# Rows behind the output projection normalised and routed one tile ahead of the old order, and the expert output's gate row loaded from ScalarE's queue

**Profiler page.** How to read it: one execution, slowest core, us unless ns; L and a number is a source line. 1 busy time by engine, 2 the same in 40 slices (tenths; PEclk the granted TensorE clock), 3 DMA queues, 4 the chain that set the end, 5 groups by cost and what they waited for, 6 DMA issues and landing times.

```text
span 1665.4 us, 32498 instructions
## 1 busy us (share of the span) xinstructions
PE 1491.0 (90%) x12731; PEld 1053.0 (63%) x12731; DVE 830.0 (50%) x1192; ACT 433.9 (26%) x804; POOL 532.5 (32%) x458
## 2 busy tenths in 40 slices
PE   4899999999989999999998995589699788979984
PEld 3677786777767887887886884345355444535541
DVE  4655534555563324354215756256356545545555
ACT  4555533444551112002002210011111111112112
POOL 2522233333424333242321210144244333424434
PEclk9899999999999999999999996789799989989997
DMA  9660012222204333352124325959999999999988
GB/s 337 167 219 26 26 54 74 63 72 67 66 25 134 120 101 109 112 163 59 50 76 158 99 88 213 406 195 401 404 401 401 401 404 401 401 403 357 401 331 303
DMA packets 175742, 345.05 MB, mean 207 GB/s; under 512 B 28072, under 2 KB 96352, under 8 KB 175664
## 3 DMA queue, kind: packets, MB, share of 16 engines
q1 hardware_dynamic: 147264, 289.51, 47.0%
q0 software_dynamic: 19680, 37.65, 6.5%
q10 hardware_dynamic: 8720, 16.80, 3.3%
HBM read 311.41 MB, written 32.39 MB: 206 GB/s over the span
## 4 chain that ended last, share of the span: by engine, by line
PE 74%; DMA 13%; DVE 6%; issue 3%; ACT 1%; POOL 1%; SPq 1%; ACTq 0%; POOLq 0%; DVEq 0%
PE ps L814 28%; PE ps L1068 14%; DMA w_exp<-in_w_exp_up 8%; PE ps L1078 7%; PE ps L980 7%; PE ps L1005 5%; DMA ada_g<-in_ada_w 2%; PE ps L878 2%; PE ps L851 2%; DMA ada<-in_ada_w 2%; PE ps L1052 2%; PE ps L939 1%; PE ps L904 1%; PE ps L950 1%; DVE br_lo L1564 1%
## 5 line engine op out<-in xcount | busy, mean ns | idle before, releaser
L1068 PE MATMUL ps<-w_exp,xT 128*32 128x256 f32 x4992 | 298.6, 393 | 46.2 <-DMA w_exp<-in_w_exp_up 39.3
L814 PE MATMUL ps<-u_hi,w_hi 128*128 128x512 f32 x768 | 310.1, 404 | 5.9 <-DVE u_lo L1469 5.7
L814 PE MATMUL ps<-u_hi,w_lo 128*128 128x512 f32 x768 | 301.6, 393 | 0.0
L814 PE MATMUL ps<-u_lo,w_hi 128*128 128x512 f32 x768 | 301.5, 393 | 0.0
L1068 PEld LDWEIGHTS ps<-w_exp,xT 128*32 128x32 f32 x4992 | 159.1, 113 | 154.4 <-issue 60.7
L617 POOL CAST w_hi<-w_raw 128x1024 fp32r<-128x1024 f32 x48 | 62.7, 1306 | 381.3 <-PE ps L814 231.2
L1794 DVE COPY w_down<-w_exp 128x4096 f32<-128x4096 f32 x78 | 179.9, 2306 | 0.0
L814 PEld LDWEIGHTS ps<-u_hi,w_hi 128*128 128x128 f32 x768 | 146.1, 190 | 44.3 <-issue 9.2
L1078 PE MATMUL ps<-w_down,actT 128*32 128x256 f32 x2496 | 153.1, 386 | 17.6 <-DVE w_down L1794 17.6
L814 PEld LDWEIGHTS ps<-u_hi,w_lo 128*128 128x128 f32 x768 | 145.7, 190 | 31.4
L814 PEld LDWEIGHTS ps<-u_lo,w_hi 128*128 128x128 f32 x768 | 146.1, 190 | 29.8 <-issue 1.0
(11 more groups left out here) (280 smaller groups left out, 2129.6 us busy)
## 6 DMA issues: line engine op xcount, KB each, us to landing
w_exp<-in_w_exp_gate SPq DMA_DIRECT2D x32, 2048.0 KB, 26.4
w_exp<-in_w_exp_up SPq DMA_DIRECT2D x32, 2048.0 KB, 26.7
w_exp<-in_w_exp_down SPq DMA_DIRECT2D x32, 2048.0 KB, 26.6
ada_g<-in_ada_w ACTq DMA_DIRECT2D x32, 512.0 KB, 3.7
w_raw<-in_w_in SPq DMA_DIRECT2D x24, 512.0 KB, 4.1
w_raw<-in_w_branch_gate SPq DMA_DIRECT2D x24, 512.0 KB, 4.0
d_y<-yb POOLq DMA_DIRECT2D x78, 128.0 KB, 7.9
bias<-d_table SPq DMA_DIRECT2D x48, 192.0 KB
```

The source lines that it names most:

```text
L814: ins = pe.matmul(ps[:, 5 + h, :], a[par][:, kc, :], b[:, kc, HF[h]], start=(n == 1), stop=(n == MM))
L1068: last = pe.matmul(ps[CAP * n:CAP * (n + 1), 2, 0:QT], x, w[n // 2][:, off:off + QT], start=(kc == 0), stop=(kc == KC - 1))
```

**Old kernel.**

| | us |
|---|---|
| time, median of 3 runs | 1671.27 (1670.78 to 1672.66) |
| span of the profiled execution | 1665.4 |
| TensorE busy | 1491.0 (90%) |
| VectorE busy | 830.0 (50%) |
| GpSimd busy | 532.5 (32%) |
| ScalarE busy | 433.9 (26%) |
| chain that ended last: TensorE | 74% of the span |
| chain that ended last: DMA | 13% of the span |

**Task.**

```python
x  = x + gt_mix[:, None, :] * (merged @ w_out[l])          # output projection
u2 = modulate(rmsnorm(x, norm_ffn_g[l]), sh_ffn, sc_ffn)   # h * (1 + scale) + shift
x  = x + gt_ffn[:, None, :] * moe_ffn(u2, w_router, router_bias, w_gate, w_up, w_down)
return rmsnorm(x, final_g)

# inside moe_ffn: 32 experts in 8 groups of 4, d_expert 512
scores = sigmoid(u2 @ w_router)
# best group by the sum of its two best biased scores, then the two best experts in it
h = silu(x_block @ w_gate[e]) * (x_block @ w_up[e]);  y = h @ w_down[e]
# y of each token's two experts, weighted by normalised scores, is added up
```

**Modification.** In the old order TensorE ran the transposition of tile t's rows two tiles behind its projection and the router three tiles behind; in the new order they run one and two tiles behind, and the router stands between the two halves of a tile. VectorE normalises a tile between the two halves of the next. The factor `x1 * sc_row` is taken ahead of the root, so that one scalar_tensor_tensor remains behind it; ScalarE's squares go to a buffer of their own (squares2) in place of u2. The copy of the transposed rows out of PSUM is divided between VectorE (lower half) and ScalarE (upper half). On SyncE's queue the store of the last x1 tile goes ahead of the first expert's weights, and the store of the last u2 tile is issued from ScalarE. The eight loads of gate_q and gate_qb are issued from ScalarE behind the sigmoid; gate_qb lies at another place in SBUF.

```diff
+        squares2 = at("squares2", 80, [P, D])
-        gate_qb = at("gate_qb", 200, [P, QT])
+        gate_qb = at("gate_qb", 201, [P, QT])
...
 # SyncE
-            for t in range(TT):
-                if t == TT - 1:
-                    sp.wait_ge(mo_ps, 2 * TT)
-                    sp.dma_start(before[:], k_before).then_inc(ld_rt, 16)
-                    for g in range(NG):
-                        src = router_bias[EPG * group_at(g):EPG * group_at(g) + EPG].partition_broadcast(P)
-                        sp.dma_start(rbias[:, EPG * g:EPG * (g + 1)], src).then_inc(ld_rt, 16)
-                    for w in "gud":
-                        load_expert(0, w)
+            for t in range(TT - 1):
                 sp.wait_ge(u2_ready, t + 1)
                 sp.dma_start(u2_d[:, t, :], u2[:, t, :]).then_inc(st_rows, 16)
                 sp.dma_start(d_x1[:, t, :], x1[:, t, :]).then_inc(st_rows, 16)
+            sp.wait_ge(mo_ps, 2 * TT)
+            sp.dma_start(before[:], k_before).then_inc(ld_rt, 16)
+            for g in range(NG):
+                src = router_bias[EPG * group_at(g):EPG * group_at(g) + EPG].partition_broadcast(P)
+                sp.dma_start(rbias[:, EPG * g:EPG * (g + 1)], src).then_inc(ld_rt, 16)
+            sp.wait_ge(x1_half, 2 * TT)
+            sp.dma_start(d_x1[:, TT - 1, :], x1[:, TT - 1, :]).then_inc(st_rows, 16)
+            for w in "gud":
+                load_expert(0, w)
+            sp.wait_ge(u2_ready, TT)
             for w in "gud":
                 load_expert(1, w)
             sp.wait_ge(st_rows, 32 * TT)
...
-            def load_gate(dst, row):
-                for q in range(4):
-                    sp.dma_start(dst[CAP * q:CAP * (q + 1), :], row[QT * q:QT * (q + 1)].partition_broadcast(CAP)).then_inc(ld_gmix, 16)
-
-            sp.wait_ge(ro_ps, TT)
-            load_gate(gate_q, d_mod[3])
-            sp.wait_ge(tok_ready4, 1)
-            load_gate(gate_qb, ada_b[0, 5 * D:6 * D])
...
 # TensorE: mix_half(t, h), router(t), normed_features(t) hold the old bodies; the new order:
+            for t in range(TT):
+                mix_half(t, 0)
+                if t >= 2:
+                    router(t - 2)
+                mix_half(t, 1)
+                if t >= 1:
+                    normed_features(t - 1)
+            router(TT - 2)
+            normed_features(TT - 1)
+            router(TT - 1)
 # and the old order:
-            for t in range(TT + 3):
-                if t < TT:
-                    for h in range(2):
...
-                if t >= 3:
-                    pe.wait_ge(u2T_ready, t - 2)
...
-                if 2 <= t <= TT + 1:
-                    pe.wait_ge(u2_ready, t - 1)
...
 # ScalarE
+            def upper_features(t):
+
+                sc.wait_ge(x2t_ps, t + 1)
+                sc.activation(u2T[:, 4:8, :].rearrange("p a b -> p (a b)"), ps[:, 5, :], ACT.Copy).then_inc(u2T_ready, 1)
+
             for t in range(TT):
+                if t:
+                    upper_features(t - 1)
+                sc.wait_ge(x1_half, 2 * t + 2)
+                ch(sc.activation(squares2[:], x1[:, t, :], ACT.Square, accum_out=ms2[:, t:t + 1]))
+                sc.activation(rstd2[:, t:t + 1], ms2[:, t:t + 1], ACT.Sqrt, scale=1.0 / D, bias=eps[:]).then_inc(root2, 1)
                 if t + 2 < TT:
                     merged_hi(t + 2)
-                sc.wait_ge(x1_half, 2 * t + 2)
-                ch(sc.activation(u2[:, t, :], x1[:, t, :], ACT.Square, accum_out=ms2[:, t:t + 1]))
-                sc.activation(rstd2[:, t:t + 1], ms2[:, t:t + 1], ACT.Sqrt, scale=1.0 / D, bias=eps[:]).then_inc(root2, 1)
+            sc.wait_ge(u2_ready, TT)
+            sc.dma_start(u2_d[:, TT - 1, :], u2[:, TT - 1, :]).then_inc(st_rows, 16)
+            upper_features(TT - 1)
             sc.wait_ge(ro_ps, TT)
             sc.activation(dd["score"][:].rearrange("p a b -> p (a b)"), ps[:, 6, 0:TT * NE], ACT.Sigmoid).then_inc(score_ready, 1)
+            for dst, row in ((gate_q, d_mod[3]), (gate_qb, ada_b[0, 5 * D:6 * D])):
+                for q in range(4):
+                    sc.dma_start(dst[CAP * q:CAP * (q + 1), :], row[QT * q:QT * (q + 1)].partition_broadcast(CAP)).then_inc(ld_gmix, 16)
...
 # VectorE
-                if 1 <= t <= TT:
-                    m = t - 1
-                    dve.wait_ge(root2, m + 1)
-                    ch(dve.reciprocal(ms2[:, m:m + 1], rstd2[:, m:m + 1]))
-                    ch(dve.scalar_tensor_tensor(u2[:, m, :], x1[:, m, :], ms2[:, m:m + 1], sc_row[:], MUL, MUL))
-                    dve.tensor_tensor(u2[:, m, :], u2[:, m, :], sh_row[:], ADD).then_inc(u2_ready, 1)
-                if t >= 2:
-                    dve.wait_ge(x2t_ps, t - 1)
-                    dve.tensor_copy(u2T[:].rearrange("p a b -> p (a b)"), ps[:, 4:6, :].rearrange("p a b -> p (a b)")).then_inc(u2T_ready, 1)
...
+            def normed(m):
+
+                dve.wait_ge(root2, m + 1)
+                ch(dve.reciprocal(ms2[:, m:m + 1], rstd2[:, m:m + 1]))
+                dve.scalar_tensor_tensor(u2[:, m, :], u2[:, m, :], ms2[:, m:m + 1], sh_row[:], MUL, ADD).then_inc(u2_ready, 1)
+
+            def lower_features(m):
+
+                dve.wait_ge(x2t_ps, m + 1)
+                dve.tensor_copy(u2T[:, 0:4, :].rearrange("p a b -> p (a b)"), ps[:, 4, :]).then_inc(u2T_ready, 1)
+
+            for t in range(TT):
+                dve.wait_ge(ld_x[t], 32)
+                mix_half(t, 0)
+                if t:
+                    normed(t - 1)
+                mix_half(t, 1)
+                if t:
+                    lower_features(t - 1)
+                ch(dve.tensor_tensor(u2[:, t, :], x1[:, t, :], sc_row[:], MUL))
+            normed(TT - 1)
+            lower_features(TT - 1)
```

More of the change, by code:

```diff
@@ new lines, in mix_half @@
+            def mix_half(t, h):
+                q = 2 * t + h
+                if h == 0:
+                    pe.wait_ge(m_ready, t + 1)
+                if q >= 4:
+                    pe.wait_ge(x1_half, q - 3)
+                n = 0
+                for kc in range(KC):
+                    if t == 0 and kc % 2 == 0:
+                        pe.wait_ge(wo_ready, WO_PIECES * h + kc // 2 + 1)
+                    for a, b in ((m_hi, wo_hi), (m_hi, wo_lo), (m_lo, wo_hi)):
+                        n += 1
+                        last = pe.matmul(ps[:, q % 4, :], a[t % 2][:, kc, :], b[h][:, kc, :], start=(n == 1), stop=(n == MM))
+                last.then_inc(mo_ps, 1)
@@ new lines, in router, with normed_features @@
+            def router(t):
+                pe.wait_ge(u2T_ready, 2 * t + 2)
+                if t == 0:
+                    pe.wait_ge(ld_wr, 16 * NG)
+                for kc in range(KC):
+                    last = pe.matmul(ps[:, 6, t * NE:(t + 1) * NE], u2T[:, kc, :], wr[:, kc, :], start=(kc == 0), stop=(kc == KC - 1))
+                last.then_inc(ro_ps, 1)
+            def normed_features(t):
+                pe.wait_ge(u2_ready, t + 1)
+                v = u2[:, t, :].rearrange("p (q c) -> p c q", c=KC)
+                for kc in range(KC):
+                    last = pe.transpose(ps[:, 4 + kc // 4, (kc % 4) * P:(kc % 4 + 1) * P], v[:, kc, :], ident[:])
+                last.then_inc(x2t_ps, 1)
@@ new lines, in mix_half @@
+            def mix_half(t, h):
+                dve.wait_ge(mo_ps, 2 * t + h + 1)
+                ch(dve.tensor_tensor(mixed[:], ps[:, (2 * t + h) % 4, :], gmix[:, HF[h]], MUL))
+                dve.tensor_tensor(x1[:, t, HF[h]], x1[:, t, HF[h]], mixed[:], ADD).then_inc(x1_half, 1)
+                dve.wait_ge(x1_half, 2 * t + h + 1)
+            def normed(m):
+                dve.wait_ge(root2, m + 1)
+                ch(dve.reciprocal(ms2[:, m:m + 1], rstd2[:, m:m + 1]))
+                dve.scalar_tensor_tensor(u2[:, m, :], u2[:, m, :], ms2[:, m:m + 1], sh_row[:], MUL, ADD).then_inc(u2_ready, 1)
```

**Predicted.** The prediction took two serial stretches with TensorE nearly idle, the projection's tail and the expert loop's start, as the bound; savings of 3 and 17 us summed to 20, giving 1651 us, between 1645 and 1660.

**Effect.** The kernel now needs 1.1% less time.

The changed kernel takes 1648.79 us (median; 1644.18 to 1654.95) and the kernel before, timed beside it, 1671.03 (1664.77 to 1672.66). The medians lie 22.2 us apart. The ratio over all runs is 0.9886 with a 95% interval of 0.9864 to 0.9909, which makes 19 us (15 to 23).

What follows compares the result with a forecast made beforehand.

Steps and rivals of the forecast that it cites:

- The projection ends later: Output projection: two more router groups and one more group of transpositions ahead of its last product, 4.4 us.
- The tail behind the last product shrinks from 21.8 to 11.7 us: From the projection's last product to the router's sigmoid: 6.7 us for the last round, about 5 for mixing and normalising.
- TensorE waits 2.5 us early in the projection for the first normalised rows: Early output projection: TensorE waits an estimated 2.5 us for normalised rows, so 3 us of the tail's 5.7 remain.
- The stop for the gate row costs 17 us: Start of the expert loop: the whole stop costs an estimated 17 us; loads issued 40 us earlier land in time.
- Both gains reach the end, since the weight stream idled: Expert loop: the weight stream idled at 56 GB/s, buffers full; an earlier first block frees them earlier, so both gains count.
- The sum of 20 us, 3 and 17 (1651): Whole kernel: 3 us from the tail plus 17 us from the gate row, 20 us faster, 1651 us.
- The loads on ScalarE's queue crawl behind the expert weights: Slower case: gather and gate wait as long as before, projection ends 7 us later, 1678 us; slower had chance 0.04.

**Why the kernel became faster, and where the prediction was right and wrong.**

The main cause is the gate row, by which every expert output is multiplied. In the kernel before, its eight small loads stood on SyncE's queue behind the first eleven weight loads of 2 MB. They were issued only from 1066.17 us on, as SyncE's timeline shows (start, us), and landed shortly before 1086.7, when these weights had drained:

```profile
1060.63 5.50 SPq L540 DMA_DIRECT2D w_exp<-in_w_exp_up  x1
1066.17 6.46 SPq L564 DMA_DIRECT2D gate_q<-d_mod  x4
1072.68 1.82 SPq L564 DMA_DIRECT2D gate_qb<-in_ada_b  x4
1104.71 0.40 SPq L540 DMA_DIRECT2D w_exp<-in_w_exp_down  x1
```

GpSimd waited 25.40 us for them, no expert output could be multiplied, and the gate and up products of the third and the fourth block (a block is 32 token rows of one expert) started 22.9 us apart instead of 6.2. The eleven weight buffers stayed full in the meantime, so the weight stream stood still: the DMA moved 40 to 55 GB/s in three slices of 7.5 us, where it otherwise moves about 400. With only these loads moved to ScalarE's queue the end came 17.4 us earlier, counted from the first product of the output projection (timed: 11 to 27 us faster); with only the new order of the rows 4.1 us; with both 22.7 and 23.0 us in two traces. The times bear out the gate row; beside it the new order is too small for them, for on one chip the medians were 1648.45 with the gate row alone and 1648.20 with both, so its share rests on the traces.

In the waits of the kernel before this shows as 14.83 us in which TensorE waits for VectorE's copy of the down weights; VectorE, in its order, stood at the product with the gate row, that waited for GpSimd, and GpSimd for the last DMA of the row. Who waited for the bias of the gate row in the kernel before (engine, line: us, times), first GpSimd's addition and then VectorE's product:

```profile
POOL gate_q L743: 25.4, 1
DVE y_s L1784: 17.2, 1
```

Point by point:

- **The projection ends later.** The prediction put two more router groups and one more group of transpositions, 4.4 us, ahead of the last product. Measured: 1003.6 to 1008.15, 4.5 us. Right.
- **The tail behind the last product shrinks from 21.8 to 11.7 us.** The tail runs from that product to the router's sigmoid; the prediction had about 5 us for mixing and normalising the last rows and 6.7 for the last round of transposition, copy and router. Measured 11.3 (1008.15 to 1019.44), of which the last rows were normalised after 4.8 and the rest took 6.5. Right.
- **TensorE waits 2.5 us early in the projection for the first normalised rows.** This step failed. The first transposition of normalised rows follows the last product ahead of it without a pause, in the timeline of the changed kernel:

```profile
925.94 0.40 PE L999 MATMUL ps<-wo_hi,m_lo 128*128 128x512 f32 x1
926.18 1.04 PE L1016 MATMUL ps<-ident,u 128*128 128x128 f32 x8
```

  VectorE had the first tile's rows ready at 923.97, 2.2 us before TensorE came to them. Behind the root their last step took 1.28 us in the new order, where the two steps that stood there took 3.11 and 1.22 us for the first tile of the old one. So the sigmoid came 6.0 us earlier where the prediction kept 3. The first block came 7.9 us earlier: the list of tokens, too, was made about 2 us faster behind the sigmoid. In the old order TensorE stood 10.0 us ahead of it with no releaser in the profile (10.3 with the gate row's loads moved alone), in the new order it waited 7.5 us for VectorE's part of the list. That stretch holds TensorE's reads of eight block counts; why they are over sooner in the new order was not tried and stays open.
- **The stop for the gate row costs 17 us.** The fourth block now starts 6.2 us behind the third instead of 22.9: 16.7 us. Right. The loads are issued 47 and 51 us earlier, not 40.
- **Both gains reach the end, since the weight stream idled.** Right for the gate row, and only in part for the new order. Alone they bring the end 17.4 and 4.1 us forward, together 22.7 to 23.0. The new order by itself starts the first block 8.4 us earlier, but the gate row on SyncE's queue still lands when the weights ahead of it have, so TensorE stops 20.0 us where it stopped 14.8. On top of the moved gate row the new order gives 5.3 to 5.6 us (22.7 or 23.0 less 17.4) of the 7.9 by which the first block is earlier. The rest is lost on the way: the first reload of a weight buffer came only 4.9 us earlier than with the gate row's loads moved alone, as SyncE was still reading block counts for 2.9 us after the buffer came free; and with these reads out of the way the end moved by only 0.5 to 0.8 us more, as nearly all of the gap in the stream is closed by then.
- **The sum of 20 us, 3 and 17 (1651).** Measured 22.2 us between the medians (1648.79) and 19 by the ratio (15 to 23 us); the traces, from the first product on, give 22.7 and 23.0: 17.4 for the gate row and 5.3 to 5.6 for the new order. By the traces the sum lacked nearly all in the new order. Two errors partly cancel there, which is luck: the early wait that did not come and the faster list made the first block 7.9 us earlier and not 3, but 2.3 to 2.6 of that never reach the end, where the prediction let all of it through.
- **The loads on ScalarE's queue crawl behind the expert weights.** This was the way to a slower time, and it did not come: the bias of the gate row landed 6.7 us after its issue, while the weight loads beside it took some 26.

How far the gain goes is set by the stream. The fourth block starts 24.3 us earlier, the first reload is issued 21.9 us earlier and the span ends 23.1 us earlier. From the first reload to the end of the span all six traces (the kernel before, the changed one twice, and the three variants) need 559.5 to 561.3 us, whatever was changed ahead of it, so an earlier first reload brings the end forward as long as the stream has a gap. With the first reload another 2.2 us earlier, by reading SyncE's block counts late, the end moved by only 0.5 to 0.8 us: the changed kernel's stream dips only to 338 and 383 GB/s in two slices, an estimated 1.5 us at 400, and then there is no gap left to close. That the stream is the bound is read from these rows, as no run changed the stream itself; TensorE's waits fit it, for later in the loop it waits for weights, 39.3 us in the kernel before and in the changed one, from 1110 us on (us in total, times, longest):

```profile
PE ps L1077 <- DMA w_exp<-in_w_exp_up: 46.0, 7, 11.2
```

Most of the lateness on SyncE's queue was in the issue itself: the last four weight loads ahead of the gate row held that queue's issues for 5 to 7 us each, and the bias was issued from 1072.68 us on. From issue to landing it then took 11.9 us; on ScalarE's queue 6.7, in a stretch in which SyncE's weights moved at about 400 GB/s. The Trainium skill, page "DMA: Bandwidth & Descriptors", section "Queues, rings and completion order", says that a DMA engine takes its descriptors of one queue's ring in order, and takes turns, packet by packet, between the queues that have work. The traces agree with it: the rows on a queue of their own did not wait for the weights on the other.

**What to carry to other kernels.**

A small load that the first turns of a loop need should not stand on the queue that prefetches for the loop: here it came behind the whole prefetch, and the loop that it stopped freed no buffer, so the prefetch stopped as well; moving it away brought the end 17.4 us forward. Before valuing a saving ahead of such a loop, look whether the stream behind it has a gap, for here a saving counted until that gap was closed, and look what else lands at the end of the same fill: with the gate row left there, a first block 8.4 us earlier only lengthened the wait for it, and the fourth block came 3.6 us earlier. Where executions differ ahead of the change, measure intervals from a common event in the traces: 17.4 and 4.1 us were read that way, where the times alone gave intervals of 16 and 8 us.

**What was not expected of the hardware.**

SyncE's 31 reads of block counts became the last wait ahead of the first reload. The changed kernel's timeline of SyncE (start, us), and then that of the kernel with the counts read late:

```profile
1058.57 6.21 SPq L541 DMA_DIRECT2D w_exp<-in_w_exp_up  x1
1082.81 0.38 SPq L541 DMA_DIRECT2D w_exp<-in_w_exp_down  x1
```

```profile
1056.85 6.20 SPq L541 DMA_DIRECT2D w_exp<-in_w_exp_up  x1
1078.55 0.37 SPq L541 DMA_DIRECT2D w_exp<-in_w_exp_down  x1
```

In the first, 18.0 us lie between the end of one issue and the start of the next, an estimated 0.58 us a read if the 31 reads fill them; the fifth block's gate and up products, which free the buffer, had ended at 1079.93. In the second the reload is issued 0.06 us after they end, at 1078.49. Before the change the same reads were hidden in the stop for the gate row: the last issue ahead of them ended at 1074.50, 30.2 us before the first reload.

The router's bias, eight loads of 2 KB, landed up to 8.2 us after its issue and became the last thing that the choice of experts waited for (the sigmoid was done at 1019.82, the bias at 1020.10), so that the choice began 0.66 us behind the sigmoid's end, where it had been 0.09 us in the kernel before.
